# Hybrid block on eight cores: suffix sums as two fp32r products, another order of the first prefix steps, a meta product over 128 rows

**Profiler page.** One profiled execution on the slowest core, in us unless ns is written; L12 is line 12 of the kernel. 1 busy time (PEld: TensorE's weight loads), 2 busy tenths in 40 slices (PEclk: granted clock), 3 DMA queues, 4 the chain that ended last, 5 costly groups with the idle time before them and its releaser, 6 DMA issues.

```text
span 399.8 us, 7150 instructions; the slowest of 8 cores (396.7 to 399.8 us)
## 1 busy us (share of the span) xinstructions
PE 386.4 (97%) x2731; PEld 353.3 (88%) x2731; DVE 276.5 (69%) x503; ACT 255.9 (64%) x487; POOL 19.9 (5%) x43
## 2 busy tenths in 40 slices
PE   4999999999999999999999999999999999999994
PEld 3886887798999999999689999999999998888883
DVE  2647975479888988888776877766767675644335
ACT  4768859798888788576555876647465656443214
POOL 0011000023111111000000000000000000000000
PEclk9999999999999999999999999999999999999998
DMA  7999950078755564115935567664646395966002
GB/s 181 320 290 279 330 188 0 2 259 228 252 182 187 181 209 141 54 50 164 313 109 158 170 215 245 213 211 175 221 139 203 131 299 206 261 211 209 2 2 105
DMA packets 21746, 72.92 MB, mean 182 GB/s; under 512 B 2416, under 2 KB 3408, under 8 KB 21712
## 3 DMA queue, kind: packets, MB, share of 16 engines
q1 hardware_dynamic: 21424, 72.07, 56.3%
q10 hardware_dynamic: 288, 0.39, 0.3%
HBM read 71.40 MB, written 1.05 MB: 181 GB/s over the span
## 4 chain that ended last, share of the span: by engine, by line
PE 83%; DMA 8%; DVE 2%; ACT 2%; SPq 2%; issue 1%; POOL 0%; ACTq 0%; DVEq 0%
PE bank L1890 10%; PE bank L1889 10%; PE bank L1891 10%; PE bank L1937 5%; PE bank L1938 5%; PE bank L1936 5%; PE bank L1466 4%; PE bank L1468 4%; PE bank L1467 4%; DMA raw_t<-own_tok 4%; PE bank L1660 3%; PE bank L1662 3%; PE bank L1661 3%; DMA raw<-w_in 3%; DMA raw<-w_out 2%; PE bank L1517 2%
## 5 line engine op out<-in xcount | busy, mean ns | idle before, releaser
L995 DVE SCALAR_TENSOR_TENSOR wl<-raw,gains,wh 128x512 fp32r<-128x512 f32 (+1 forms) x127 | 91.9, 780 | 17.0 <-ACT wh L605 16.9
L605 ACT ACTIVATE wh<-raw,gains 128x512 fp32r<-128x512 f32 (+1 forms) x127 | 85.2, 739 | 20.6 <-DMA raw<-w_gu 9.9
L1889 PE MATMUL bank<-ht_hi,wh 128*128 128x256 f32 x352 | 97.6, 277 | 0.1
L1890 PE MATMUL bank<-ht_lo,wh 128*128 128x256 f32 x352 | 97.4, 277 | 0.0
L1891 PE MATMUL bank<-ht_hi,wl 128*128 128x256 f32 x352 | 97.4, 277 | 0.0
L1889 PEld LDWEIGHTS bank<-ht_hi,wh 128*128 128x128 f32 x352 | 66.1, 188 | 0.5 <-issue 0.5
L1890 PEld LDWEIGHTS bank<-ht_lo,wh 128*128 128x128 f32 x352 | 66.1, 188 | 0.0
L1891 PEld LDWEIGHTS bank<-ht_hi,wl 128*128 128x128 f32 x352 | 66.1, 188 | 0.0
L993 DVE TENSOR_TENSOR wl<-raw,wh 128x1024 fp32r<-128x1024 f32 x22 | 26.7, 1224 | 20.7 <-ACT wh L603 20.7
L603 ACT ACTIVATE wh<-raw 128x1024 fp32r<-128x1024 f32 x22 | 23.1, 1060 | 26.5 <-PE bank L1938 17.7
L1466 PE MATMUL bank<-kz_hi,p_hi 128*128 128x272 f32 x120 | 36.1, 301 | 0.1
(11 more groups left out here) (244 smaller groups left out, 786.8 us busy)
## 6 DMA issues: line engine op xcount, KB each, us to landing
raw<-w_gu SPq DMA_DIRECT2D x44, 512.0 KB, 4.8
raw<-w_down SPq DMA_DIRECT2D x22, 512.0 KB, 4.7
raw_t<-pre_tok SPq DMA_DIRECT2D x16, 512.0 KB, 4.5
raw_f<-pre_feat SPq DMA_DIRECT2D x15, 512.0 KB, 6.3
raw<-w_in SPq DMA_DIRECT2D x14, 512.0 KB, 9.1
raw<-w_out SPq DMA_DIRECT2D x8, 512.0 KB, 4.9
home<-w_in SPq DMA_DIRECT2D x4, 512.0 KB, 12.2
home<-w_kz SPq DMA_DIRECT2D x4, 272.0 KB, 10.5
```

The costliest lines, as they stand in the source:

```text
L605: e = act.activation(hi[:, o:o + w], src[:, o:o + w], ACT.Copy, scale=g)
L995: e = dve.scalar_tensor_tensor(out=lo[:, c], in0=src[:, c], scalar=g, in1=hi[:, c].bitcast(F32), op0=ALU.mult, op1=ALU.subtract)
L1889: pe.matmul(out, w_hi, hi, start=k == 0 and m % 2 == 0, stop=False)
L1890: pe.matmul(out, w_hi, lo, start=False, stop=False)
```

**Old kernel.**

- time, median of 3 runs: 400.03 us (399.66 to 405.32)
- profiled execution, its own time: 401.74 us
- span of its slowest core (all cores 396.7 to 399.8): 399.8 us
- TensorE busy: 386.4 us (97%)
- VectorE busy: 276.5 us (69%)
- ScalarE busy: 255.9 us (64%)
- GpSimd busy: 19.9 us (5%)
- TensorE's wait ahead of the first outer product, for the attention mean: 0.53 us
- VectorE, token subtraction of 128x1024 (L1037): 1.22 us; its successor starts 1.14 us after it did
- share of the chain that ended last: TensorE, DMA: 83%, 8%

**Task.**

```python
log_a = jax.nn.log_sigmoid((z_g @ w_gla_gate[l]).astype(f32) + b_gla_gate[l].astype(f32)) / GLA_GATE_TAU
G = jnp.cumsum(log_a..., axis=2)
G_tot = G[:, :, -1]
k_dec = kc * jnp.exp(G_tot[:, :, None] - G)
dS = jnp.einsum('bnthk,bnthv->nbhkv', k_dec, vc)
...
out = (jnp.einsum('bnkgqs,bnskd->bnqkgd', p[..., :n_win], vw)
       + jnp.einsum('bnkgqm,bmkd->bnqkgd', p[..., n_win:], v_meta))
```

**Patch.** In tiles 4 to 15 (`PARTS`) GpSimd copies the log gates, rounded to fp32r, into `la_hi`, VectorE subtracts that from the log gates into `la_lo`, and TensorE multiplies both by an fp32r copy of the constant matrix, into the same bank; the other tiles keep the fp32 product. In the meta product the probabilities and the values get rows 64 to 127, set to zero once, and the product runs over 128 rows. The order of ScalarE's and VectorE's lists changes in the first prefix steps, and VectorE's low part of the tokens now stands ahead of the low part of the features in most steps; in the last step the low part of the gates comes behind that of the tokens, and the turned gate input behind both. Declarations of the new counters are left out.

```diff
@@ -79,6 +79,8 @@
 SPLIT_STEPS = (8, 10, 12)
+PARTS_FROM = TILES + 2
+PARTS = range(PARTS_FROM, NT - 1)
@@ -199,8 +201,11 @@
     k_t = [sbuf1(f"k_t{t}", [P, K_ALL]) for t in range(TILES)]
+    with ExitStack() as early:
+        la_hi = early.enter_context(nc.sbuf_tensor("la_hi", [P, KEYW], F32R))
+        la_lo = early.enter_context(nc.sbuf_tensor("la_lo", [P, KEYW], F32R))
     v_0 = [sbuf1(f"v_0{t}", [P, KV_HEADS * HD]) for t in range(TILES)]
-    v_m = sbuf1("v_m", [4 * META, 4 * HD])
+    v_m = sbuf1("v_m", [P, 4 * HD])
     pt_flat = [b[:, :, :].rearrange("p h q -> p (h q)") for b in pt]
@@ -231,6 +236,7 @@
     kd_lo = [sbuf1(f"kd_lo{i}", [P, KEYW], F32R) for i in range(2)]
+    later_r = sbuf1("later_r", [P, P], F32R)
     first.close()
@@ -530,12 +536,21 @@
-        for pi in range(TILES + 6):
+        for pi in range(TILES + 1):
+            x_roots(pi)
+        pool.wait_ge(cst_in, 16 * CONSTS)
+        pool.tensor_copy(later_r[:, :], later).then_inc(later_ok, 1)
+        for pi in range(TILES + 1, PARTS_FROM + 3):
             x_roots(pi)
         pool.wait_ge(a_v_ok, 1)
         pool.tensor_tensor(a_r, a_v, to_root, ALU.pow).then_inc(a_root, 1)
-        for pi in range(TILES + 6, NR):
-            x_roots(pi)
+        pool.wait_ge(pv_mm, 2 * TILES)
+        for n in PARTS:
+            pool.wait_ge(carry_ok, n - TILES + 1)
+            pool.wait_ge(suf_mm, n)
+            pool.tensor_copy(la_hi[:, :], la[n % 2][:, :]).then_inc(la_hi_ok, 1)
+            if n + 3 < NR:
+                x_roots(n + 3)
@@ -820,6 +835,7 @@
         att_squares(1)
+        prep_tok(0)
         prep_squares(TILES + 2)
@@ -833,18 +849,21 @@
                 prep_hi(n + 3)
-                prep_tok(j)
+                prep_tok(1)
                 prep_squares(n + 3)
                 continue
             if j <= FILL:
                 prep_hi(n + 3)
-            if j < 3:
-                prep_tok(j)
-            if 1 < j < PRE - 1:
+                if j == 1:
+                    prep_squares(n + 3)
+                else:
+                    prep_tok(j)
+                continue
+            if j < PRE - 1:
                 prep_squares(n + 2)
             if j > 3:
                 prep_tok(j)
-            if FILL < j < PRE - 2:
+            if j < PRE - 2:
                 prep_hi(n + 3)
@@ -1074,6 +1093,12 @@
+        def gate_lo(n):
+            if n not in PARTS:
+                return
+            dve.wait_ge(la_hi_ok, n - PARTS_FROM + 1)
+            dve.tensor_tensor(la_lo[:, :], la[n % 2][:, :], la_hi[:, :].bitcast(F32), ALU.subtract).then_inc(la_lo_ok, 1)
+
         def decayed_k(n):
@@ -1164,6 +1189,9 @@
         for i in range(2):
+            dve.memset(pt[i][4 * META:P, 4, :], 0.0)
+        dve.memset(v_m[4 * META:P, :], 0.0).then_inc(pad_ok, 1)
+        for i in range(2):
             dve.memset(z_s[i][:, RANK:RANK + 1], 1.0)
@@ -1206,7 +1234,7 @@
-        dve.tensor_tensor(v_m[:, :].rearrange("p (b g d) -> p b g d", b=2, g=2),
+        dve.tensor_tensor(v_m[0:4 * META, :].rearrange("p (b g d) -> p b g d", b=2, g=2),
                           B[6][0:4 * META, 3 * P:4 * P].rearrange("p (b d) -> p b d", b=2).unsqueeze(2).broadcast_to(
@@ -1240,32 +1268,43 @@
         prep_lo(TILES + 2)
-        for t in range(TILES):
-            sigmoid_0(t)
+        tok_lo(0)
         extra = {4: att_scale, 7: sigmoid_2}
         for j in range(PRE):
             n = j + TILES
             parts_z(n)
-            if j >= 1:
-                log_gate(n - 1)
-
-                if j <= FILL:
-                    turned_z(n)
-                    if j == 2:
-                        decayed_k(n - 2)
-                        att_mean()
-                    prep_lo(n + 3)
-            if j > 2:
-                decayed_k(n - 2)
-            if j > FILL or j == 0:
+            if j == 0:
+                prep_lo(n + 3)
                 turned_z(n)
-            if j == 0 or FILL < j < PRE - 2:
+                tok_lo(1)
+                continue
+            log_gate(n - 1)
+            if j <= FILL:
+                turned_z(n)
+                if j == 2:
+                    att_mean()
+                    decayed_k(n - 2)
                 prep_lo(n + 3)
+                if j == 2:
+                    tok_lo(j)
+                sigmoid_0(j - 1)
+                continue
+            decayed_k(n - 2)
+            if j < PRE - 1:
+                turned_z(n)
+            if j > 3:
+                tok_lo(j)
+            gate_lo(n - 1)
+            if j == PRE - 1:
+                turned_z(n)
             if j in extra:
                 extra[j]()
-            tok_lo(j)
+            if j < PRE - 2:
+                prep_lo(n + 3)
+            if j == 3:
+                tok_lo(j)
             if j in SPLIT_STEPS:
@@ -1591,10 +1630,11 @@
                 pe.wait_ge(q_t_ok, TILES)
+                pe.wait_ge(pad_ok, 1)
             elif c == 0:
                 pe.wait_ge(att_ok, t)
             p = pt[i % 2]
-            pe.matmul(ATT[:, c * 4 * HD:(c + 1) * 4 * HD], p[0:4 * META, 4, :], v_m[:, :], start=True, stop=False)
+            pe.matmul(ATT[:, c * 4 * HD:(c + 1) * 4 * HD], p[:, 4, :], v_m[:, :], start=True, stop=False)
             values = kv[t][:, P:2 * P] if c else v_0[t][:, :]
@@ -1633,6 +1673,13 @@
             pe.wait_ge(dec_ok, n)
+            if n in PARTS:
+                pe.wait_ge(la_lo_ok, n - PARTS_FROM + 1)
+                if n == PARTS_FROM:
+                    pe.wait_ge(later_ok, 1)
+                pe.matmul(SUF[:, 0:KEYW], later_r[:, :], la_hi[:, :], start=True, stop=False)
+                pe.matmul(SUF[:, 0:KEYW], later_r[:, :], la_lo[:, :], start=False, stop=True).then_inc(suf_mm, 1)
+                return
             pe.wait_ge(la_ok, n + 1)
@@ -1676,7 +1723,7 @@
                     ready(("KZ", k // 2))
-                if k == (6 if n - TILES in (2, 3) else 4) and between is not None:
+                if k == (5 if n - TILES in (2, 3) else 4) and between is not None:
                     turn_z(between)
```

More of the change, by code:

```diff
@@ L308, in program @@
     f_in, t_in = [sem(f"f_in{i}") for i in range(FEAT_SLOTS)], [sem(f"t_in{i}") for i in range(3)]
-    init, gate_w_ok = sem("init"), sem("gate_w_ok")
+    init, gate_w_ok, pad_ok, later_ok = sem("init"), sem("gate_w_ok"), sem("pad_ok"), sem("later_ok")
     x_first_ok, f_edge_in, e_hi_ok, e_lo_ok = (sem(n) for n in ("x_first_ok", "f_edge_in", "e_hi_ok", "e_lo_ok"))
@@ L316, in program @@
     gate_mm, abs_ok, exp_ok, ln_ok = sem("gate_mm"), sem("abs_ok"), sem("exp_ok"), sem("ln_ok")
-    la_ok = sem("la_ok")
+    la_ok, la_hi_ok, la_lo_ok = sem("la_ok"), sem("la_hi_ok"), sem("la_lo_ok")
     suf_mm, dec_ok, carry_ok, kd_ok, kd_hi_ok = (
```

**Predicted.** TensorE was taken to lead the chain of waits from the prefix steps to the stage behind them; 400.0 - 2.3 - 0.8 - 0.9 + 4.1 + 1.9 + 0.2 = 402.2 us, range 398.8 to 404.8.

**Outcome.** Slower: a run takes 2.1% more time than it did.

The kernel with the change takes 408.15 and 409.33 us, the kernel before 399.95 us (median of 4). The ratio is 1.021 with a 95% interval of 1.018 to 1.024: slower by 2.1%, some 8.5 us.

What follows compares the result with a forecast made beforehand.

Steps and rivals of the forecast that it cites:

- The first steps gain 0.9 us: First prefix steps: the attention mean ahead of the decayed keys and a more even VectorE list remove some 0.9 us of waits.
- Ten stands of 0.4 us: Prefix from step 4 on: the gates' low part comes late, so TensorE stands 0.4 us in ten steps, 4.1 us.
- Savings of 0.19 us in each suffix: Suffix of 12 tiles: two fp32r products for one fp32 product save 0.19 us each, 2.3 us.
- One stand of 1.9 us in the last step: Last prefix step: the token subtraction waits for ScalarE's copy, so suffix 15 starts near 172.2 us, not 170.23 us: 1.9 us.
- The steps with extra work lose 0.2 us: Prefix steps with extra work: VectorE's idle second in a plain step is used up, so these lose perhaps 0.2 us.
- Four meta products save 0.8 us: Attention stage: the meta product over 128 rows takes 0.43 us, not 0.62 us over 64; four save 0.8 us.
- The added work hides: Plain prefix steps: the changed list uses up VectorE's idle second, with no loss counted for that in these steps.

**Why the prediction was wrong.**

The forecast was 402.2 us, from 4.0 us of savings and 6.2 us of losses; measured were some 408.5 us. The direction and the main mechanism (a late low part of the gates makes TensorE stand) held. What failed is the term of 0.9 us that the first steps were to gain: they lost 0.1 to 5.1 us, by core. A term for TensorE's clock was missing, and two terms were too small, one on either side.

The main cause of the slower kernel is where VectorE's list makes the low part of the gates: behind the turned gate input, which TensorE delivers late in the step, and behind a 1.2 us token subtraction. TensorE stands for it in ten steps and once more in the last. With that subtraction moved right behind the decayed keys, and nothing else changed, the kernel took 401.1 us, the time of the kernel before. The second cause is ScalarE's squares of a tile that hasn't landed: put back to step 2 alone, the kernel took 403.8 to 406.2 us; both moved, it is 0.9% faster than before.

- **The first steps gain 0.9 us.** Wrong in sign, and the largest miss. From the first prefix key product to the suffix of tile 4 (the first one in two products) were 21.1 to 21.2 us before and 21.3 to 26.2 us after. The attention mean ahead of the decayed keys did end its wait of 0.53 us, though a wait of 0.3 us for a turned gate input came in its place. But ScalarE's squares of the fourth prefix tile moved ahead of the evacuation of the keys, which the forecast did not price, and their load took 6.2 us on core 2 and 9.85 us on core 7. TensorE stood 0.4 to 4.0 us for it. With the squares put back the stretch takes 20.7 to 20.8 us, so the rest of the new order gains 0.4 us, and the squares cost 0.5 to 5.4 us. As the time is that of the slowest core, the long ones count.
- **No term for the clock.** Five of eight cores ran at 1.2 GHz for some 3.4 us behind the wait of the last step. From their last suffix in two products to the feed-forward block they took 43.2 to 43.6 us, and 44.2 us on one with 0.86 us of later waits, where the two cores that kept the clock and had no such waits took 41.7 and 41.8 us: 1.5 to 1.9 us more. With only the last step's subtraction moved, no core had it. Three cores had a half clock at the early wait too; they lost 1.1 to 1.5 us more than their wait there, the other five 0.1 to 0.3 us more. TensorE: Matmul & The Clock Gate, a page of the Trainium skill, says in its section "HAM oscillation — how this bites in real kernels" that a wait for data can return the engine to half rate, so that the work behind it starts cold; the traces agree, but waits of 2.0 us did so on some cores and left others alone.
- **Ten stands of 0.4 us.** The suffix came late as forecast, 0.60 us behind the gate product and not 0.12 us, but each stand costs more than that: steps are 6.82 us with them and 6.21 us without, 0.6 us each, 6.0 us for the forecast 4.1 us. The two suffix products and the next one take 0.1 us longer when the row of products has been broken, and in some of the steps the outer products follow each other more slowly too. The profile shows only 0.31 us of idle time, as it counts from the shown end of the gate product, 0.28 us behind its start, where in an unbroken row the next product starts after 0.12 us. This term was mis-sized by 2 us.
- **Savings of 0.19 us in each suffix.** The product gives just that: 0.36 us from the start of the suffix to the second product behind it, and 0.55 us before. But with both positions mended the steps are 6.21 us against 6.52 us, 0.31 us each and 3.0 us in ten steps; the other 0.1 us of a step lies in the pace of the outer products behind the suffix, 0.114 us for 0.118 us. No run shows what sets that pace.
- **One stand of 1.9 us in the last step.** This held. The wait was 2.02 us, and from the suffix of tile 14 to that of tile 15 are 6.2 to 6.3 us on all cores, 4.24 us before, 4.36 us with both positions mended.
- **The steps with extra work lose 0.2 us.** Not seen: no step is longer than 6.87 us, and the plain ones reach 6.86 us.
- **Four meta products save 0.8 us.** The attention stage became 1.1 us shorter on every core. The product took 0.43 us for 0.62 us, as forecast. It also starts 0.23 us behind the product ahead of it, not 0.33 us, and the second product behind it comes 0.05 us after the first, not 0.16 us. That is 0.4 us for each and 1.6 us for four, of which 0.5 us are given back, half of it in a new wait for the probabilities. TensorEngine Tiling (Array Packing), a page of the Trainium skill, states under Key Properties that "Mode switching requires drain"; the 0.10 us ahead of the product that went with the 64 rows agrees.
- **The added work hides.** This held. The kernel with both positions mended has all twelve copies (0.59 us each) and all low parts (0.42 us), and its steps are the shortest of all; the decayed keys that run beside the copy take 0.47, 0.37 and 0.49 us in the mean, before 0.47, 0.36 and 0.49 us.

The two slowest cores against the same cores of the kernel before, in us, cut at the first prefix key product, at the suffixes of tiles 4, 14 and 15 (on core 7 at 77.04, 103.25, 171.42 and 177.64 us after, and 78.43, 99.53, 164.74 and 168.98 us before), and at the end:

| stretch | forecast | core 7 | core 0 |
|---|---|---|---|
| up to the first prefix key product | -0.8 | -1.4 | -2.7 |
| first steps | -0.9 | +5.1 | +3.2 |
| ten steps with their suffixes | -2.3 + 4.1 + 0.2 = +2.0 | +3.0 | +3.0 |
| last step | +1.9 | +2.0 | +2.0 |
| behind it | none | +0.1 | +2.3, of it 0.86 a wait for `state` |
| sum | +2.2 | +8.7 | +7.8 |

So on both cores the first steps are the largest miss, and on core 0 the half clock is the next. The first row holds the 1.1 us of the attention stage; the rest of it, by which the own keys start earlier, differs from core to core and was not followed up.

In one sum for core 7, against the kernel with both positions mended: prefix 93.4 - 82.5 = 10.9 us (5.4 us in the first steps, 5.5 us in nine of the stands) and the stretch behind it 49.0 - 46.6 = 2.4 us (1.9 us in the last step, the rest the tenth stand), minus 0.6 us by which the stages ahead were shorter, 12.7 us; the spans differ by 406.3 - 393.6 = 12.7 us.

What stays open is why some cores lose the clock at a wait that leaves it up on others: in one execution all eight had the same 2.02 us and five lost it, and a core with an early wait of 3.3 us kept it while one with 2.2 us did not. Of 13 early waits of 2.0 to 4.0 us in all traces six went with a half clock, of those of up to 1.5 us none.

**What to carry to other kernels.**

When an operand gets an extra preparation step, put it in the engine's list where the engine idles anyway, here right behind the decayed keys; behind an item that waits for the consumer's own later work (the turned gate input) it comes late in every step, whatever the engine's load. An in-order engine must not take a freshly requested tile ahead of work that is ready: the wait for the load then falls on everybody behind it, and it differs from core to core. And price a stand of the engine that leads by the length of the step with and without it, not by the idle time shown. For a single long stand add a possible stretch at half clock: here those of 2.0 to 4.0 us brought it in about half of the cases, and those of up to 1.5 us never.

**What the hardware showed.**

- A stand shown as 0.31 us lengthened the step by 0.6 us.
- Behind a single wait of 2.02 us TensorE ran at 1.2 GHz for some 3.4 us on 10 of 16 cores, at a price of 1.5 to 1.9 us on the five cores of the kernel with the change; ten waits of 0.31 us, one in each step, never brought it.
- A 256-column fp32 product in a row of fp32r products takes 0.19 us more than two fp32r products, from its start to the second product behind it (0.55 us against 0.36 us). The step is longer by 0.31 us, as the 24 fp32r products behind follow each other at 0.118 us and not at 0.114 us; the cause of that is open.
- The same 512 KB load, issued at the same point of the program in one execution, took 6.2 us on one core and 9.85 us on another.
